# The delta rule's scan with the state's chain issued first and the norms a chunk later, and attention's scores issued ahead of its transposes

**Profiler page.** The page is one execution under the profiler, slowest core; times in us unless marked ns, Lnnn a source line. Parts: engine busy times, 40 slices in busy tenths (PEclk is TensorE's granted clock), DMA queues, the critical chain, the costliest instruction groups (busy, mean ns, idle before and its releaser), DMA issues. The chain is left out here.

```text
span 2660.2 us, 33243 instructions
## 1 busy us (share of the span) xinstructions
PE 2389.1 (90%) x12564; PEld 1149.9 (43%) x12564; DVE 1046.4 (39%) x2301; ACT 490.6 (18%) x1140; POOL 224.5 (8%) x248
## 2 busy tenths in 40 slices
PE   7999878968886899999999968999899999999974
PEld 3444666434443555667544422333233342333323
DVE  4856564751111555458522162223232222222215
ACT  3233531021111311166111021000000000000003
POOL 0000000001101000048400001000000000000002
PEclk9999777879997899899999989999999999999996
DMA  8534403679998600010311067999999999999995
GB/s 341 224 127 150 151 1 112 260 288 363 418 384 350 236 32 3 32 64 1 131 64 63 0 282 302 411 420 416 419 419 393 418 420 419 420 418 419 419 419 185
DMA packets 144197, 691.32 MB, mean 260 GB/s; under 512 B 14908, under 2 KB 42684, under 8 KB 78488
## 3 DMA queue, kind: packets, MB, share of 16 engines
q1 hardware_dynamic: 120920, 635.19, 59.1%
q0 software_dynamic: 9376, 31.73, 3.2%
q10 hardware_dynamic: 13744, 22.30, 2.3%
HBM read 640.14 MB, written 49.02 MB: 259 GB/s over the span
## 5 line engine op out<-in xcount | busy, mean ns | idle before, releaser
L2044 PE MATMUL bank<-ring,ex_xt 128*64 128x512 f32 (+4 forms) x2240 | 364.1, 518 | 25.9 <-DMA ring<-in_up 23.4
L2044 PE MATMUL bank<-x_spare,ex_xt 128*64 128x512 f32 (+4 forms) x1504 | 267.8, 508 | 16.9 <-DMA x_spare<-in_up 16.0
L2044 PEld LDWEIGHTS bank<-ring,ex_xt 128*64 128x64 f32 (+2 forms) x2240 | 129.3, 134 | 243.0 <-issue 194.3
L2085 PE MATMUL bank<-ring,ex_at 128*32 128x256 f32 (+2 forms) x1168 | 191.8, 506 | 10.6 <-DMA ring<-in_down 8.2
L2168 ACT ACTIVATE ex_xt<-bank 128x512 f32<-128x512 f32 (+1 forms) x85 | 42.7, 526 | 830.9 <-PE bank L2025 825.8
L2044 PEld LDWEIGHTS bank<-x_spare,ex_xt 128*64 128x64 f32 (+2 forms) x1504 | 97.1, 133 | 175.2 <-issue 140.6
L1992 POOL DMA_INDIRECT ex_x<-rows,index x74 | 71.1, 961 | 1079.7 <-PE bank L2025 1054.7
L2085 PE MATMUL bank<-x_spare,ex_at 128*64 128x512 f32 (+2 forms) x720 | 136.9, 523 | 14.3 <-DMA x_spare<-in_down 11.8
L2319 DVE COPY ex_y<-bank 128x512 f32<-128x512 f32 (+1 forms) x83 | 48.1, 599 | 250.7 <-PE bank L2085 250.6
L2553 PE MATMUL bank<-hT,ring 128*128 128x512 f32 x320 | 142.5, 599 | 2.5 <-ACT hT L2603 2.5
L2276 DVE TENSOR_TENSOR ex_hb<-bank,ex_bias 128x512 f32<-128x512 f32 x40 | 27.5, 687 | 223.3 <-PE bank L2044 223.3
(11 more groups left out here) (583 smaller groups left out, 3300.8 us busy)
## 6 DMA issues: line engine op xcount, KB each, us to landing
ring<-in_up SPq DMA_DIRECT2D x170, 1024.0 KB, 24.1
x_spare<-in_up SPq DMA_DIRECT2D x120, 1024.0 KB, 27.9
ring<-in_down SPq DMA_DIRECT2D x82, 1024.0 KB, 27.7
x_spare<-in_down SPq DMA_DIRECT2D x64, 1024.0 KB, 24.6
hT<-in_up SPq DMA_DIRECT2D x30, 1024.0 KB, 26.3
ring<-in_w_in SPq DMA_DIRECT2D x14, 2048.0 KB, 12.9
ring<-in_w_ada SPq DMA_DIRECT2D x12, 2048.0 KB, 8.4
ring<-in_w_mod SPq DMA_DIRECT2D x12, 2048.0 KB, 7.6
```

The costliest lines, as they stand in the source:

```text
L2044: last = nc.tensor.matmul(k.ps[up_bank(b, p, r)][g * rows:(g + 1) * rows, 0:c.stop - c.start], rows_in, w[:, c], start=kk == 0, stop=kk == ...
L2085: last = nc.tensor.matmul(out, rows_in, w[:, g * width:(g + 1) * width], start=f == 0, stop=f == FT - 1)
```

**Timings so far.**

| what | value |
|---|---|
| TensorE matmuls busy, whole span | 2389.1 us (90%) |
| VectorE busy, whole span | 1046.4 us (39%) |
| GpSimd busy, whole span | 224.5 us (8%) |
| first matmul of the attention phase, of the scan, of the output projection | 239.16, 410.50, 476.19 us |
| second chunk of the scan: TensorE, modulation rows (L1265) | 2.07 us |
| second chunk: TensorE, att @ vn (L1290) | 2.00 us |
| second chunk: TensorE, state update (L1294) | 1.11 us |
| second chunk: TensorE, modulation columns (L1273) | 0.95 us |
| second chunk: TensorE, transposes of the output (L1254) | 0.66 us |
| first chunk: the 8 matmuls of keys and queries with the state (L1280, L1281) | 410.50 to 412.48 us |
| GpSimd, one multiplication of 128x512 (L1176) | 1.03 to 1.15 us |

**Reference program.**

```python
# gated delta rule, per head, chunk by chunk; S is the state (64 x 64), T the chunk's triangular inverse
S = 0
for c in range(4):
    r   = v[c] - eG[c] * (k[c] @ S)          # what the old state already says of the keys
    vn  = beta[c] * (T[c] @ r)
    o   = eG[c] * (q[c] @ S) + att[c] @ vn
    S   = eT[c] * S + (dec[c] * k[c]).T @ vn
    out[c] = o / sqrt(mean(o * o) + 1e-6) * g_out * z[c]
# attention, per head and chunk n of queries; keys of chunks n-1 and n
s = mask(q @ k.T / 8);  m = max(s.max(-1), sink);  p = exp(s - m)
o = p @ v / (p.sum(-1) + exp(sink - m))
```

**Modification.** In the scan, the keys' matmuls come before the queries' and are signalled apart; the state update comes before att @ vn; the modulation's rows are issued in two halves (one before the wait for `vn`, one at the chunk's end), its columns a chunk later, and the transposes two chunks later. The norm's squares go to ScalarE, and the products with z and the gain to GpSimd (the gain multiplied into z ahead); VectorE keeps the sum of squares, the reciprocal and the last product, one chunk later. In attention, two calls change places.

```diff
             def _(pool):
+                def aged_keys(c):
                     if c >= 1:
                         pool.wait_ge(s["smm"], c)
                     pool.tensor_tensor(H8(kd[:]), H8(t["kvt"][:, 0, c, :]), bc(t["dec"][:, 1, c, :], HD), ALU.mult).then_inc(s["kd"], 1)
+                def gate_gain(c):
+                    pool.tensor_tensor(H8(t["z"][:, c, :]), H8(t["z"][:, c, :]), bm(k.r("g_out"), GH), ALU.mult).then_inc(s["zg"], 1)
+                aged_keys(0)
+                gate_gain(0)
+                gate_gain(1)
+                for c in range(NT):
+                    if c + 1 < NT:
+                        aged_keys(c + 1)
+                    pool.wait_ge(s["out"], c + 1)
...
+                    pool.tensor_tensor(oz[:], out[:, c % 2, :], t["z"][:, c, :], ALU.mult).then_inc(s["oz"], 1)
+                    if c + 2 < NT:
+                        gate_gain(c + 2)
...
             def _(act):
+                def squares(c):
+                    act.wait_ge(s["out"], c + 1)
+                    act.activation(sq[:], out[:, c % 2, :], ACT.Square).then_inc(s["osq"], 1)
+                def root(c):
+                    act.wait_ge(s["ms"], c + 1)
+                    act.activation(st[:], st[:], ACT.Sqrt, scale=1.0 / HD, bias=k.c("eps")).then_inc(s["rt"], 1)
...
+                act.activation(k.warm[:], k.c("one"), ACT.Sqrt)
                 for c in range(NT):
+                    if c >= 1:
+                        squares(c - 1)
+                    if c >= 2:
+                        mixed(c - 2)
+                    if c >= 1:
+                        root(c - 1)
                     act.wait_ge(s["mmm"], c + 1)
...
             def _(dve):
-                def finish(c):
...
+                def mean_squares(c):
+                    dve.wait_ge(s["osq"], c + 1)
+                    dve.tensor_reduce(st[:], H8(sq[:]), AX.X, ALU.add).then_inc(s["ms"], 1)
+                def normed(c):
                     dve.wait_ge(s["rt"], c + 1)
                     dve.reciprocal(st[:], st[:])
                     dve.drain()
+                    dve.wait_ge(s["oz"], c + 1)
+                    dve.tensor_tensor(H8(out[:, c % 2, :]), H8(oz[:]), bc(st[:], HD), ALU.mult).then_inc(s["o"], 1)
...
                     dve.tensor_tensor(r[:], t["kvt"][:, 1, c, :], r[:], ALU.subtract).then_inc(s["r"], 1)
+                    dve.wait_ge(s["qmm"], c + 1)
+                    dve.tensor_tensor(H8(S[:]), H8(S[:]), bc(eT, HD), ALU.mult)
                     dve.tensor_tensor(H8(qs[:]), H8(k.ps[1][:, :]), bc(eG, HD), ALU.mult)
                     dve.wait_ge(s["vmm"], c + 1)
                     dve.tensor_tensor(H8(vn[:]), H8(k.ps[2][:, :]), bc(t["beta"][:, c, :], HD), ALU.mult).then_inc(s["vn"], 1)
-                    dve.tensor_tensor(H8(S[:]), H8(S[:]), bc(eT, HD), ALU.mult)
                     if c >= 1:
-                        finish(c - 1)
+                        mean_squares(c - 1)
+                    dve.wait_ge(s["smm"], c + 1)
+                    dve.tensor_tensor(g4(r[:]), g4(k.ps[4][:, :]), bm(k.c("block"), 4), ALU.mult)
+                    dve.drain()
+                    dve.tensor_tensor(S[:], S[:], r[:], ALU.add).then_inc(s["state"], 1)
...
+                    dve.tensor_tensor(out[:, c % 2, :], k.ps[3][:, :], qs[:], ALU.add).then_inc(s["out"], 1)
+                    if c >= 1:
+                        normed(c - 1)
...
             def _(pe):
...
                     for m in range(4):
                         last = nc.tensor.matmul(k.ps[0][:, m * P:(m + 1) * P], t["qkv"][:, 4 + m, tok], S[:, m * P:(m + 1) * P], start=True, stop=True)
+                    last.then_inc(s["ks"], 1)
+                    for m in range(4):
                         last = nc.tensor.matmul(k.ps[1][:, m * P:(m + 1) * P], t["qkv"][:, m, tok], S[:, m * P:(m + 1) * P], start=True, stop=True)
-                    last.then_inc(s["ks"], 1)
-                    modulation_rows(c)
+                    last.then_inc(s["qmm"], 1)
+                    if c >= 2:
+                        out_transposes(c - 2)
                     pe.wait_ge(s["r"], c + 1)
...
                     last.then_inc(s["vmm"], 1)
+                    if c >= 1:
+                        modulation_columns(c - 1)
+                    modulation_rows(c, 0)
                     pe.wait_ge(s["vn"], c + 1)
-                    for h in range(GH):
-                        last = nc.tensor.matmul(k.ps[3][:, h * HD:(h + 1) * HD], t["att"][:, c * GH + h, :], vn[:, h * HD:(h + 1) * HD], start=True, stop=True)
-                    last.then_inc(s["omm"], 1)
                     pe.wait_ge(s["kd"], c + 1)
                     for m in range(4):
                         last = nc.tensor.matmul(k.ps[4][:, m * P:(m + 1) * P], kd[:, m * P:(m + 1) * P], vn[:, m * P:(m + 1) * P], start=True, stop=True)
                     last.then_inc(s["smm"], 1)
-                    modulation_columns(c)
-                    if c >= 1:
-                        out_transposes(c - 1)
+                    for h in range(GH):
+                        last = nc.tensor.matmul(k.ps[3][:, h * HD:(h + 1) * HD], t["att"][:, c * GH + h, :], vn[:, h * HD:(h + 1) * HD], start=True, stop=True)
+                    last.then_inc(s["omm"], 1)
+                    modulation_rows(c, 1)
+                out_transposes(NT - 2)
+                modulation_columns(NT - 1)
                 out_transposes(NT - 1)
...
                 for u in range(len(units)):
-                    transposes(u)
                     if u + 2 < len(units):
                         scores(u + 2)
+                    transposes(u)
```

More of the change, by code:

```diff
@@ L1158, in gdn_scan_phase @@
         S = sb("s_state", [P, GW])
-        r, vn, qs, kd, sq = (sb(f"s_{n}", [P, GW]) for n in ("r", "vn", "qs", "kd", "sq"))
+        r, vn, qs, kd, sq, oz = (sb(f"s_{n}", [P, GW]) for n in ("r", "vn", "qs", "kd", "sq", "oz"))
         out = sb("s_o", [P, 2, GW])
@@ L1163, in gdn_scan_phase @@
         mrow = sb("s_mrow", [P, 512])
-        names = ("wide2", "mmm", "mrow", "mcol", "state", "ks", "r", "vmm", "vn", "qs", "qsb", "omm", "kd", "smm", "o", "osq", "ms", "rt", "fin", "tmm", "tsb", "oread")
+        names = ("wide2", "mmm", "mrow", "mcol", "state", "ks", "qmm", "r", "vmm", "vn", "omm", "kd", "zg", "smm", "out", "osq", "ms", "rt", "oz", "o", "tmm", "tsb")
         s = {n: k.sem(f"s_{n}") for n in names}
@@ L1172, in _ @@
             def _(pool):
-                for c in range(NT):
+                def aged_keys(c):
                     if c >= 1:
@@ L1176, in _ @@
                     pool.tensor_tensor(H8(kd[:]), H8(t["kvt"][:, 0, c, :]), bc(t["dec"][:, 1, c, :], HD), ALU.mult).then_inc(s["kd"], 1)
+                def gate_gain(c):
[7 more added lines that the diff above has]
+                    pool.wait_ge(s["out"], c + 1)
+                    pool.wait_ge(s["zg"], c + 1)
+                    if c >= 1:
+                        pool.wait_ge(s["o"], c)
+                    pool.tensor_tensor(oz[:], out[:, c % 2, :], t["z"][:, c, :], ALU.mult).then_inc(s["oz"], 1)
+                    if c + 2 < NT:
+                        gate_gain(c + 2)
             @block.scalar
             def _(act):
+                def squares(c):
[4 more added lines that the diff above has]
+                    act.activation(st[:], st[:], ACT.Sqrt, scale=1.0 / HD, bias=k.c("eps")).then_inc(s["rt"], 1)
                 def mixed(c):
-                    act.wait_ge(s["fin"], c + 1)
-                    act.activation(st[:], st[:], ACT.Sqrt, scale=1.0 / HD, bias=k.c("eps")).then_inc(s["rt"], 1)
                     act.wait_ge(s["tmm"], c + 1)
                     act.activation(t["mix"][:, 0:4, c * P:(c + 1) * P], g4(k.ps[5][:, :]), ACT.Copy).then_inc(s["tsb"], 1)
+                act.activation(k.warm[:], k.c("one"), ACT.Sqrt)
                 for c in range(NT):
+                    if c >= 1:
[4 more added lines that the diff above has]
+                        root(c - 1)
                     act.wait_ge(s["mmm"], c + 1)
@@ L1191, in _ @@
                     act.activation(mrow[:], k.ps[6][:, :], ACT.Copy).then_inc(s["mrow"], 1)
-                    if c >= 1:
-                        mixed(c - 1)
+                squares(NT - 1)
+                mixed(NT - 2)
+                root(NT - 1)
                 mixed(NT - 1)
@@ L1208, in finish @@
                     dve.drain()
-                    dve.tensor_tensor(H8(o), H8(o), bc(st[:], HD), ALU.mult).then_inc(s["o"], 1)
+                    dve.wait_ge(s["oz"], c + 1)
+                    dve.tensor_tensor(H8(out[:, c % 2, :]), H8(oz[:]), bc(st[:], HD), ALU.mult).then_inc(s["o"], 1)
                 dve.memset(S[:], 0.0).then_inc(s["state"], 1)
@@ L1237, in _ @@
                     dve.tensor_tensor(S[:], S[:], r[:], ALU.add).then_inc(s["state"], 1)
-                finish(NT - 1)
+                    if c >= 2:
+                        dve.wait_ge(s["tmm"], c - 1)
+                    dve.wait_ge(s["omm"], c + 1)
```

(19 more changed lines are left out.)

**Estimate beforehand.** TensorE's own work was to set the scan's period once the norm left the chain. About 10.8 us off the scan and half a microsecond off attention made 2654.95 - 11.3, about 2644 us, between 2638.5 and 2649.5.

**Effect.** The edit saved 0.78% of the run time.

The kernel after takes 2634.32 us, the median of four runs (2632.95 to 2634.83), beside 2655.36 us for the kernel before (four runs, 2653.21 to 2656.34). The ratio is 0.9922 with a 95% interval of 0.9908 to 0.9936: 21 us faster, between 17 and 24. The forecast was 2644, with a range of 2638.5 to 2649.5.

The account below looks back on a forecast made before the run.

Parts of the forecast that it names:

- the norm's leaving the chain makes TensorE the bound: Scan: with the norm off the chain and VectorE released after four matmuls instead of eight, TensorE itself should set the period.
- a new chunk takes 12 us, the last part 11 and the end 9, 54 us in all: Scan: 12 us a chunk, 10 for the first, 11 for the last up to att @ vn, 9 after; 54 replacing 64.8.
- The allowance of 1.2 us a chunk for waits: Scan, TensorE: some waiting for `r`, taking a chunk from 10.8 us of work to 12 us.
- GpSimd's new work would be absorbed: Scan: GpSimd gets three multiplications a chunk; VectorE's spare time should hold most of the slowdown, 1.26 us against the usual 0.69.
- attention gives half a microsecond: Attention: VectorE is nearly always busy, idle 3.8 us before the scores over 16 units, so the new order gives about 0.5 us.
- the 10.8 forecast: Scan: about 10.8 us less, from 54 us in place of 64.8.
- The strongest way to the other side: Scan: TensorE at its lower clock and GpSimd holding up VectorE, 16 us a chunk and a longer tail, 2657 us.

**Why the prediction was right in kind and too small.**

The main cause of the 21 us is the scan's shorter chain: where TensorE had its full clock in both, up to the last transposes, the old scan (its waits filled with idle matmuls) took 58.19 us and the new one 47.99, so the change is worth 10.2 us there, half of the gain. By time, the scan's change alone, with attention left as before, gave 10.6 us (7 to 16).

Within the scan the order on TensorE is the larger part. With TensorE's old order put back and all else kept, the kernel took 2645.03 us, 8.4 less than the kernel before measured beside it, so over half of the gain was lost (ratio to before 0.9978, against 0.9922 for the whole change). With the new order kept and the norm put back into VectorE's part of the chain it took 2638.29, 15.1 less (0.9937, 0.9919 to 0.9954, which overlaps the interval of the whole change). Part of both losses is clock: in their profiled executions two chunks of the first kernel took 14.7 and 14.8 us at half clock and one of the second 15.05, and the whole change has no such chunk. At full clock, by one chunk of each kernel, a chunk of the old scan takes 13.54 us, with TensorE's old order alone put back 11.83 (without transposes, its first microsecond at half clock), with the norm alone put back 11.03, and with the whole change 10.31: the order is worth 1.5 us a chunk on top of the rest, the norm's place 0.7, both together 3.2.

- **That the norm's leaving the chain makes TensorE the bound** was right. In the old chain VectorE added to the state only after the norm. In the new one only the sum of squares still stands ahead of it. TensorE works with 0.23 us of waiting before T @ r in the third chunk (1.44 and 0.92 in the first two) and still has other work when the state is ready, in a chunk of 10.31 us; the sum of its work at full clock had been given as 10.8.
- **That a new chunk takes 12 us, the last part 11 and the end 9, 54 us in all,** is the step that failed, by size. Measured were 10.25, 10.56 and 10.31 us for the first three chunks, 9.5 for the last up to att @ vn (437.36 to 446.82) and 6.0 for the end (to 452.85), 46.6 in all. 54 had been put in place of 64.8, so the scan gave 18.2 us in these traces and not 10.8. Of the 7.4 us between, 3.1 are in the second and third chunk, 1.5 in the last and 3.0 in the end; the first took 0.25 more than its 10. The allowance of 1.2 us a chunk for waits was hardly needed, since the columns and half of the rows stand in the very waits it was for, and TensorE's work without the wait took 10.1 us (10.31 - 0.23), not 10.8. The end had been priced longer because ScalarE and GpSimd take part; but GpSimd's product, 448.67 to 449.94, was done before VectorE's last product, which needs it, began at 450.36.
- **That GpSimd's new work would be absorbed** was right from the third chunk on. VectorE's scaling of the state took 1.76 us beside a GpSimd product, 0.68 alone, and `vn` was still in time for TensorE's next group. In the first chunk the subtraction for r took 1.47 us beside GpSimd, 0.70 in the third, and TensorE did wait for it: 1.44 us there and 0.92 in the second chunk, where it waited 0.66 in both once the norm's work was taken off GpSimd.
- **That attention gives half a microsecond,** since VectorE is nearly always busy there, was too little: in the old trace VectorE was busy for 33.5 of the 40 us from 241 to 281. In traces with its end at full clock it takes 49.8 us in the new order and 50.8 in the old. In two of four traces with the old order the clock stood at half at attention's end and in the preparation's start, in none of four with the new one; from attention's table load to the scan the old order shows 168.1 to 171.1 us, the new one 166.3 to 167.2. By time, attention alone gave 1 us (between 4.0 faster and 1.6 slower). That its order keeps the clock up is not shown: with the old order and the new scan the clock was full there.
- **The forecast set no price on the half clock of the old scan** beside the chain's own. Idle matmuls that filled the old scan's waits kept the clock full and gave 4.0 us (1.1 to 6.6). At full clock in both, the scans are 58.19 and 47.99 us, so the change to the chain is worth 10.2: close to the 10.8 forecast, but by luck, as the forecast compared a scan at half clock with one that was priced too slow.
- **The strongest way to the other side,** half clock through the new scan and GpSimd on the chain, did not come. A part of it is real: with the scan's change alone the clock fell in the first chunk, which cost 3.2 us there.

Worked out, 10.2 for order and norm, 4.0 for the clock in the scan and 1 to 4 up to the scan make 15 to 18 us of the 21, whose interval begins at 17. The same sum for the scan's change alone, 10.2 + 4.0 - 3.2 for its first chunk at half clock, is 11.0, and 10.6 was measured. But the two changes measured apart, 10.6 and 1, do not add up to 21. Whether attention's order also decides where the clock falls in the scan, or the first chunk fell by chance, no run shows. The rest can't be placed: after the scan, where the code is the same, the eight traces differ by up to 9.2 us (2175.4 to 2184.6 from the output projection's start to the end). What makes the clock fall in one execution and not in another stays open too.

**What to carry to other kernels.**

On a chain between two engines, release each step by the smallest group that it needs, put the update of what is carried ahead of what only leaves, and let unrelated work stand where the engine would wait; here that was worth more at full clock (1.5 us a chunk) than taking the norm out of VectorE's part of the chain (0.7). Once one engine is busy without gaps, price the stage by the sum of its work at full clock and don't add waits that the new order has filled. Before a long stage in one trace is called typical, look for the granted clock in it, and compare stages only where it is the same.

**What the runs showed of the hardware that was not expected.**

VectorE beside GpSimd is held up by the kind of operand. In the kernel after, a VectorE operation with one input from PSUM (at 428.24) took its usual 0.69 us while a GpSimd product ran (427.89 to 429.17), and the scaling of the state, which reads two SBUF tensors, took 1.76 instead of 0.68. GpSimd in turn took 1.72 us for a product (at 429.12) that took 1.26 in the chunk before. The Trainium skill says this in "SBUF — State Buffer", section "SBUF: two separate sides": a GpSimd operation that reads SBUF and a VectorE operation with two SBUF inputs share a port pair that one of them holds for a whole instruction while the other waits. The trace agrees: 0.69 against 1.76.

The same code of the old scan took 61.5 us in one trace and 66.2 in another. Of the 4.7 us between, 1.1 are VectorE's last product of the norm, which took 1.26 us beside GpSimd in two chunks and 0.69 without it; in the rest, rows of TensorE ran at half clock in one trace and at full in the other. A chunk of 13.54 us at full clock is 15.4 and 16.0 where keys and queries run at half.
